# Three moves in a two-layer hybrid kernel: the second even mixer's first factors made in the block ahead, the first norm taken by token tile, the first expert refill issued ahead of the fifth down matrix

### What is the reference?

```
def _rms(x, g, eps=NORM_EPS):
    xf = x.astype(jnp.float32)
    y = xf * lax.rsqrt(jnp.mean(xf * xf, axis=-1, keepdims=True) + eps)
    return (y * g.astype(jnp.float32)).astype(x.dtype)
...
def _chunk_gla(q, k, v, logf):
    ...
    bcum = jnp.cumsum(logf, axis=-2)
    ...
    def step(s, inp):
        qc, kc, vc, bc = inp
        b_last = bc[..., -1, :]
        o_inter = jnp.einsum('bhtd,bhdv->bhtv', qc * jnp.exp(bc), s)
        dec = jnp.exp(jnp.where(incl, bc[..., :, None, :] - bc[..., None, :, :], -jnp.inf))
        attn = jnp.einsum('bhtd,bhsd,bhtsd->bhts', qc, kc, dec)
        o = o_inter + attn @ vc
        s = jnp.exp(b_last)[..., None] * s + jnp.einsum('bhsd,bhsv->bhdv', kc * jnp.exp(b_last[..., None, :] - bc), vc)
        return s, o
...
    h = x
    for layer in range(DEPTH):
        hn = _rms(h, norm_mix[layer])
        if layer % 2 == 0:
            p = jnp.matmul(hn, ev_w_in[j]).astype(jnp.float32)
            ya = _rwkv7_mix(p[..., :RW_IN], ...)
            yb = _hgrn2_mix(p[..., RW_IN:], lb_table[j], hg_norm[j])
            mix = jnp.matmul(jnp.concatenate([ya, yb], axis=-1), ev_w_out[j])
        ...
        h = h + mix.astype(h.dtype)
        ffn = _hmoe(_rms(h, norm_ffn[layer]), ...)
        h = h + ffn.astype(h.dtype)
    return _rms(h, norm_final)
```

### What was edited?

The first norm moves into the first block and goes tile by tile: each tile of x has its own semaphore, and square, root, scaling, transposes and the gain follow as the tile comes in. The first weights are loaded right behind x. In the second mixer the factors of chunk 0 (`minus`, `exps`, `products`) are made in the last chunk of `rwkv_chunks`, the factor S32 of that chunk in another tile, and in `hgrn` the centring of the last RWKV-7 chunk moves behind the differences of chunk 2. In `moe`, of both layers, the first refill of a gate and an up matrix is issued ahead of the fifth expert's down matrix. The bodies of `exps`, `minus` and `products` in `hgrn` go; they are those of the new class.

```diff
@@ -159,15 +159,19 @@
         return self.par[:, c:c + 1]
 
 
-def constants(b):
+def constants(b, m):
 
...
         block = ctx.enter_context(nc.Block())
-        rows_in, rows_zero, x_in = b.sem("rows_in"), b.sem("rows_zero"), b.sem("x_in")
+        rows_in, rows_zero, gain_in, gains_in = (b.sem(x) for x in ("rows_in", "rows_zero", "gain_in", "gains_in"))
+        x_in = [b.sem(f"x{i}_in") for i in range(NT)]
         masks, rows_turned, squared = b.sem("masks"), b.sem("rows_turned"), b.sem("squared")
+        rooted, known, scaled, turned, low_taken, high_taken = (
+            b.sem(f"start_{x}") for x in ("rooted", "known", "scaled", "turned", "low_taken", "high_taken"))
+        gain = b.par[:, PAR_AT["norm_mix"]:PAR_AT["norm_mix"] + KD]
         where = []
         for name, n in PAR_ROWS:
...
+            sp.dma_start(gain, d["norm_mix"][0].rearrange("(p k) -> p k", k=KD)).then_inc(gain_in, 16)
             for i in range(NT):
-                sp.dma_start(b.h[:, i, :], d["x"][0, P * i:P * i + P, :]).then_inc(x_in, 16)
+                sp.dma_start(b.h[:, i, :], d["x"][0, P * i:P * i + P, :]).then_inc(x_in[i], 16)
+            even_load(b, sp, m, 0)
             sp.wait_ge(rows_zero, 1)
             for dst, src in where:
                 sp.dma_start(dst, src).then_inc(rows_in, 16)
+            even_load(b, sp, m, 1)
+            for dst, name in ((m.lora2[0:64, :], "rw_w2"), (m.lora2[64:128, :], "rw_a2"), (m.g2[:, :], "rw_g2")):
+                sp.dma_start(dst, d[name][0]).then_inc(b.sem("even_lora_in"), 16)
 
         @block.gpsimd
         def _(pool):
...
@@ -221,90 +230,76 @@
         def _(act):
             for name in ("norm_mix", "norm_ffn"):
                 at = PAR_AT[name]
-                for layer in range(2):
+                for layer in range(1 if name == "norm_mix" else 0, 2):
                     act.dma_start(b.par[:, at + 8 * layer:at + 8 * layer + 8],
-                                  d[name][layer].rearrange("(p k) -> p k", k=KD)).then_inc(b.sem("gains_in"), 16)
-            act.wait_ge(x_in, 16 * NT)
+                                  d[name][layer].rearrange("(p k) -> p k", k=KD)).then_inc(gains_in, 16)
+
+            def root(i):
+                act.wait_ge(x_in[i], 16)
+                act.wait_ge(squared, i + 1)
+                square_tile(b, i, waste[:, 0, :]).then_inc(squared, 1)
+                act.wait_ge(squared, i + 2)
+                nc.scalar.activation(b.rstd[:, i:i + 1], b.ss[:, i:i + 1], ACT.Sqrt, scale=1.0 / D,
+                                     bias=b.eps[:, 0:1]).then_inc(rooted, 1)
+
+            act.wait_ge(b.sem("pool_steps"), 1)
+            nc.scalar.activation(waste[:, 1, 0:1], b.eps[:, 0:1], ACT.Sqrt).then_inc(squared, 1)
             for i in range(NT):
-                square_tile(b, i, waste[:, i % 2, :]).then_inc(squared, 1)
-                if i % 2:
-                    act.wait_ge(squared, i + 1)
-            act.wait_ge(b.sem("gains_in"), 64)
+                root(i)
+            act.wait_ge(gains_in, 48)
 
         @block.vector
         def _(dve):
             nc.vector.memset(rows[:, :, :], 0.0).then_inc(rows_zero, 1)
+
+            def scale(i):
+                dve.wait_ge(rooted, i + 1)
+                nc.vector.reciprocal(b.rstd[:, i:i + 1], b.rstd[:, i:i + 1]).then_inc(known, 1)
+                dve.wait_ge(known, i + 1)
+                nc.vector.tensor_scalar(m.xn[:, i, :], b.h[:, i, :], b.rstd[:, i:i + 1], None, ALU.mult).then_inc(scaled, 1)
+
+            def take(i):
+                for half in range(2):
+                    dve.wait_ge(turned, 2 * i + half + 1)
+                    nc.vector.tensor_tensor(m.hT[:, 4 * half:4 * half + 4, P * i:P * i + P],
+                                            b.bank[2 * (i % 2) + half].rearrange("p (q s) -> p q s", q=4),
+                                            gain[:, 4 * half:4 * half + 4].rearrange("p (q o) -> p q o", o=1).broadcast_to([P, 4, P]),
+                                            ALU.mult).then_inc(high_taken if half else low_taken, 1)
+
+            scale(0)
+            dve.wait_ge(gain_in, 16)
+            for i in range(1, NT):
+                scale(i)
+                take(i - 1)
+            take(NT - 1)
             dve.wait_ge(rows_turned, 2)
             n = PAR_AT["norm_mix"]
-            nc.vector.tensor_copy(b.par[:, 0:n], b.bank[0][:, 0:n])
-            nc.vector.tensor_copy(b.par[:, P:2 * P], b.bank[1][:, 0:P])
+            nc.vector.tensor_copy(b.par[:, 0:n], b.bank[4][:, 0:n])
+            nc.vector.tensor_copy(b.par[:, P:2 * P], b.bank[5][:, 0:P])
 
         @block.tensor
         def _(pe):
             pe.wait_ge(masks, 1)
             pe.wait_ge(b.sem("pool_steps"), 3)
+            for i in range(NT):
+                pe.wait_ge(scaled, i + 1)
+                if i >= 2:
+                    pe.wait_ge(low_taken, i - 1)
+                    pe.wait_ge(high_taken, i - 1)
+                by_k = m.xn[:, i, :].rearrange("p (q k) -> p k q", k=KD)
+                for half in range(2):
+                    for q in range(4):
+                        last = nc.tensor.transpose(b.bank[2 * (i % 2) + half][:, P * q:P * q + P], by_k[:, 4 * half + q, :],
+                                                   b.ident[:, :])
+                    last.then_inc(turned, 1)
             pe.wait_ge(rows_in, 16 * len(where))
             for i in range(2):
-                nc.tensor.transpose(b.bank[i][:, 0:P], rows[:, i, :], b.ident[:, :]).then_inc(rows_turned, 1)
+                nc.tensor.transpose(b.bank[4 + i][:, 0:P], rows[:, i, :], b.ident[:, :]).then_inc(rows_turned, 1)
 
 
 def square_tile(b, i, waste):
 
     return b.nc.scalar.activation(waste, b.h[:, i, :], ACT.Square, accum_out=b.ss[:, i:i + 1])
-
-
-def norm_into(b, tag, gain_at, xn, hT, first_loads):
...
@@ -384,14 +379,6 @@
     _, c, width = EVEN_LOADS[n]
     w_in = b.dram["ev_w_in"][0].rearrange("(p k) n -> p k n", k=KD)
     sp.dma_start(m.w[:, n % 2, :, 0:width], w_in[:, :, c:c + width]).then_inc(b.sem(f"even_w_in{n % 2}"), 16)
-
-
-def even_first_loads(b, sp, m):
-
-    even_load(b, sp, m, 0)
-    even_load(b, sp, m, 1)
-    for dst, name in ((m.lora2[0:64, :], "rw_w2"), (m.lora2[64:128, :], "rw_a2"), (m.g2[:, :], "rw_g2")):
-        sp.dma_start(dst, b.dram[name][0]).then_inc(b.sem("even_lora_in"), 16)
 
 
 def even_project(b, m):
@@ -748,6 +735,7 @@
     Bt = m.hT[:, 0:4, :]
     Kt = m.hT[:, 4:8, :]
     Yt = m.Yt = m.TMP
+    factors = HgrnFactors(b, m)
     S, SP = (m.rw_state[:, n, :].rearrange("p (j v) -> p j v", j=4) for n in range(2))
     NEW = m.rw_state[:, 2, :].rearrange("p (j v) -> p j v", j=4)
     alpha, beta, k_, r_ = m.EA, m.A, m.K, m.R
...
@@ -968,6 +956,8 @@
                     if f == ("B", 1) and c:
                         act.wait_ge(y_centred, c)
                         nc.scalar.activation(y_squares(m), Yt[:, c - 1, :], ACT.Square).then_inc(y_squared, 1)
+                        if c + 1 == NT:
+                            factors.exps(act, 0)
 
         @block.vector
         def _(dve):
@@ -1010,7 +1000,9 @@
                     four = bank[:, :].rearrange("p (h s) -> p h s", h=4)
                     hs = slice(4 * g, 4 * g + 4)
                     if name == "dS" and c + 1 == NT:
+                        factors.minus(0)
                         variance(c - 1)
+                        factors.products(dve, 0)
                         continue
                     wait_filled(dve, c, f)
                     if name == "dS":
@@ -1068,6 +1060,60 @@
     return nc.vector.tensor_scalar(var, var, 1.0 / 64, RW_LN_EPS, ALU.mult, ALU.add)
 
 
+class HgrnFactors:
+
+
+    def __init__(self, b, m):
+        self.nc, self.m = b.nc, m
+        self.exponent, self.s_exped, self.ke_exped, self.qe_exped = (
+            b.sem(f"hg_{x}") for x in ("exponent", "s_exped", "ke_exped", "qe_exped"))
+        self.s_ready, self.ke_ready, self.qe_ready = (b.sem(f"hg_{x}") for x in ("s_ready", "ke_ready", "qe_ready"))
+
+    def s32(self, c):
+
+        return self.m.EP if c else self.m.R
+
+    def of(self, t, c, size):
+        return t[:, :, P * c:P * c + P].rearrange("p a (n s) -> p a n s", s=size)
+
+    def minus(self, c):
+        m, V = self.m, self.nc.vector
+        places = ((self.s32(c), 64, 31), (m.A, 128, 63)) + (((m.K, 128, 127),) if c + 1 < NT else ())
+        for t, size, place in places:
+            v = self.of(m.CB, c, size)
+            V.tensor_tensor(self.of(t, c, size), v, v[:, :, :, place:place + 1].broadcast_to([P, 4, P // size, size]),
+                            ALU.subtract).then_inc(self.exponent, 1)
+
+    def exps(self, act, c):
+        m, A = self.m, self.nc.scalar
+        for n, (t, size) in enumerate(((self.s32(c), 64), (m.A, 128))):
+            act.wait_ge(self.exponent, 3 * c + n + 1)
+            v = self.of(t, c, size)
+            A.activation(v[:, :, :, 0:size // 2], v[:, :, :, 0:size // 2], ACT.Exp, scale=-1.0).then_inc(self.s_exped, 1)
```

(71 more changed lines are left out.)

### What did one profiled run look like?

One profiled execution on the slowest core, in us unless ns is written; L12 is line 12 of the kernel. 1 busy time (PEld: TensorE's weight loads), 2 busy tenths in 40 slices (PEclk: granted clock), 3 DMA queues, 4 the chain that ended last, 5 costly groups with the idle time before them and its releaser, 6 DMA issues. The chain is left out here.

```text
span 1409.6 us, 21605 instructions
## 1 busy us (share of the span) xinstructions
PE 1192.8 (85%) x9062; PEld 741.5 (53%) x9062; DVE 514.0 (36%) x1064; ACT 298.3 (21%) x564; POOL 144.3 (10%) x219
## 2 busy tenths in 40 slices
PE   5999999997996699777749999999889669977771
PEld 3444444797744576555524444454764457655450
DVE  2257732347513532111131442562461353211114
ACT  2261212215212300000033114601421230000002
POOL 0000000000000222121200000000100022211220
PEclk9999999997798799999979999999999879999996
DMA  4213141003073799999961112121037379999994
GB/s 166 78 43 110 48 156 15 2 1 121 1 297 126 277 415 414 414 417 415 408 227 60 60 60 80 40 75 30 1 120 288 135 280 416 415 416 414 415 396 189
DMA packets 98898, 283.44 MB, mean 201 GB/s; under 512 B 36249, under 2 KB 37392, under 8 KB 82418
## 3 DMA queue, kind: packets, MB, share of 16 engines
q1 hardware_dynamic: 89522, 261.05, 47.7%
q0 software_dynamic: 7552, 16.80, 3.3%
q10 hardware_dynamic: 1728, 4.21, 0.8%
HBM read 264.98 MB, written 25.43 MB: 206 GB/s over the span
## 5 line engine op out<-in xcount | busy, mean ns | idle before, releaser
L1773 PE MATMUL psum<-ring,work 128*64 128x128 f32 x3328 | 206.6, 278 | 59.4 <-issue 45.4
L1773 PEld LDWEIGHTS psum<-ring,work 128*64 128x64 f32 x3328 | 185.6, 139 | 103.8 <-issue 76.6
L2448 PE MATMUL psum<-ring,work 128*128 128x512 f32 x448 | 192.8, 592 | 0.0
L501 PE MATMUL psum<-ring,work 128*128 128x512 f32 x416 | 179.4, 593 | 1.6 <-PEq L262 1.0
L2448 PEld LDWEIGHTS psum<-ring,work 128*128 128x128 f32 x448 | 85.0, 190 | 106.7 <-issue 106.7
L501 PEld LDWEIGHTS psum<-ring,work 128*128 128x128 f32 x416 | 78.9, 190 | 100.5 <-issue 99.7
L1865 ACT ACTIVATE work<-psum 128x128 f32<-128x128 f32 x62 | 17.2, 278 | 407.9 <-PE psum L1773 407.9
L1783 PE MATMUL psum<-ring,work 128*64 128x512 f32 x416 | 98.5, 594 | 2.7 <-DVE work L2047 2.2
L1383 PE MATMUL psum<-work 128*128 128x512 f32 x192 | 85.2, 593 | 3.5 <-PEq L1098 1.8
L2058 DVE COPY work<-psum 128x512 f32<-128x512 f32 x62 | 42.9, 691 | 95.2 <-PE psum L1783 95.2
L2047 DVE COPY work<-psum 128x128 f32<-128x128 f32 x64 | 18.6, 291 | 139.1 <-PE psum L1778 139.0
(11 more groups left out here) (543 smaller groups left out, 1458.1 us busy)
## 6 DMA issues: line engine op xcount, KB each, us to landing
ring<-in_moe_w_gate SPq DMA_DIRECT2D x52, 1024.0 KB, 23.3
ring<-in_moe_w_up SPq DMA_DIRECT2D x52, 1024.0 KB, 23.2
ring<-in_moe_w_down SPq DMA_DIRECT2D x52, 1024.0 KB, 23.4
work<-in_od_w_in SPq DMA_DIRECT2D x8, 2048.0 KB, 8.0
work<-in_ev_w_in SPq DMA_DIRECT2D x7, 2048.0 KB, 8.0
work<-in_moe_w_gate SPq DMA_DIRECT2D x12, 1024.0 KB, 23.7
work<-in_moe_w_down SPq DMA_DIRECT2D x12, 1024.0 KB, 24.3
work<-in_moe_w_up SPq DMA_DIRECT2D x12, 1024.0 KB, 23.9
```

The lines of the kernel that those rows point to most:

```text
L501: last = nc.tensor.matmul(bank, w[:, k, P * jj:P * jj + P], m.hT[:, k, :], start=(k == 0), stop=(k == KD - 1))
L1773: last = nc.tensor.matmul(bank[WIN * f:WIN * f + WIN, 0:P], x[:, k, :], w[:, k, P * f:P * f + P], start=(k == 0), stop=(k == KD - 1))
L2448: last = nc.tensor.matmul(bank, w[:, k, P * j:P * j + P], m.hT[:, k, :], start=(k == 0), stop=(k == KD - 1))
```

### What were the times without the change?

| what | value |
|---|---|
| time, median of 3 runs | 1410.39 us (1399.63 to 1411.17) |
| the profiled execution: its own time, its span | 1411.5 us, 1409.6 us |
| busy share of PE, DVE, ACT, POOL | 85%, 36%, 21%, 10% |
| granted TensorE clock over the span | 0.949 |
| DMA over the span | 283.44 MB, mean 201 GB/s |
| DMA while the experts run, in most slices | 414 to 418 GB/s |
| x moved, in 1 us slices from 3 to 8 us | 339, 400, 397, 401, 352 GB/s |
| first four scalings (128x1024, VectorE) | 2.74 us |
| one read of PSUM with the gain (128x512, VectorE) | 0.75 us |
| table load of ScalarE | 1.28 us each |
| first `weights` products on TensorE, from 337.78 | 2.38 us |
| `products` of chunk 0 on VectorE | four of 0.42 us, one of 0.69 |
| end of the first expert's up product, layer 0 | 476.93 us |
| the fifth down matrix issued, then the first refill | 479.02, 479.45 us |
| next refill issued (a down matrix) | 490.80 us |

### Faster or slower?

The edit saved 0.58% of the run time.

The changed kernel takes 1396.96 us (median of 20 runs, 1391.71 to 1404.11); the kernel before, on the same chips, 1404.19 us (20 runs, 1399.63 to 1411.72). The ratio is 0.9942 with a 95% interval of 0.9924 to 0.9960, which is 8.1 us off 1404.19 (5.6 to 10.7); the two medians themselves lie 7.2 us apart. The forecast was 1400.5 us, which is 9.8 us off the 1410.4 us first measured for the kernel before. The two profiled executions lie further apart: spans of 1409.6 and 1390.9 us, 18.7 us, with mean granted clocks of 0.949 and 0.955.

The account below looks back on a forecast made before the run. It took TensorE's wait for x and then VectorE's pace to bound the start, VectorE the second mixer, and later posts the refill. 8.3 + 1.3 + 0.2 = 9.8 us off 1410.4 gave 1400.5 us, between 1393 and 1406.

Parts of the forecast that it names:

- the same sum: Whole kernel: 8.3 (start) + 1.3 (second mixer) + 0.2 (experts) = 9.8 us off the time before.
- The start: First norm: work begins per tile of x instead of after all of x; first projection matmul sooner, 8.3 us off.
- The 17.2 us given for the first matmul: Start: four tiles at some 2.4 us of VectorE from 6.5 give 16.2; parameter copies and block's end make 17.2.
- The first weights: Start: loaded behind x and not after the block, they should be in by 12 us.
- The second mixer: VectorE's 13.6 us stretch to the second tile's mask gets 1.3 us shorter, although TensorE begins 3.6 us sooner.
- 1.7 and 0.7 were forecast: Second mixer, given back by VectorE: 1.7 us waiting for TensorE's first weights, 0.7 for a square centring no longer hides.
- 1.9 and 2.0 taken out: Second mixer, removed from VectorE's stretch: one set of differences (1.9 us) and one of products (2.0 us).
- The experts' refill: Experts, both layers: refill goes out some 2.5 us sooner, but mostly idle time moves forward; 0.2 us gained in all.
- The way to a slower kernel: Table load and refill traffic hit last state products and gathers; norm reloads tables, 2.56 us a tile; near 1414 us.

### Why was the prediction right?

The forecast was 1400.5 us, 9.8 us less than the 1410.4 us first measured for the kernel before. The change took 8.1 us (5.6 to 10.7) off, to 1396.96 us, from a kernel before that measured 1404.19 us over more runs. The main cause is the start: the first projection matmul came at 16.50 us in place of 25.48, and with only the new first block in place the kernel took 0.9962 (0.9937 to 0.9987) of the time before. By a fit of all timed runs against their mean granted clock (0.92 us for each 0.001) that is 6.7 ± 1.1 us less at equal clock, of 9.3 ± 0.9 us for the whole change. The forecast time lies 3.5 us above the one measured, and two errors stand behind that which partly cancel: the base of 1410.4 us, a median of 3 runs, was 6.2 us above the median of 20, and the gain was put too large. From 1404.19 the same sum gives 1394.4 us, 2.6 below the time measured.

**The start, forecast 8.3 us.** The mechanism is as forecast: VectorE works through the tiles from 7.0 to 15.9 us, TensorE is busy from the first matmul on, and the block of the second mixer starts 8.5 us sooner. The 17.2 us given for the first matmul fits the three profiles with the new start and early loads, 16.50, 16.9 and 17.5 us. The term was still too large, on the side of the kernel before: the prediction took its 25.48 us from one profile, and the old start with its loads in place gave 24.6 and 23.8 us in the two other profiles. The means of the two sets of three lie 7.7 us apart, against 8.3 forecast and 6.7 ± 1.1 measured. Most of the distance between 25.48 and 23.8 stands in the reads of PSUM in the old norm, which follow TensorE's transposes. In the profile before they came like this:

```profile
19.79 0.69 ACT L279 ACTIVATE ring<-psum,par 128x512 f32<-128x512 f32 x1 [4.41 <-PE psum L305]
21.49 0.69 ACT L279 ACTIVATE ring<-psum,par 128x512 f32<-128x512 f32 x1 [1.02 <-PE psum L305]
23.20 0.69 ACT L279 ACTIVATE ring<-psum,par 128x512 f32<-128x512 f32 x1 [1.02 <-PE psum L305]
24.49 0.69 ACT L279 ACTIVATE ring<-psum,par 128x512 f32<-128x512 f32 x1 [0.60 <-PE psum L305]
```

and in the profile of a kernel with the same start, with only the first refill moved, like this:

```profile
19.33 0.69 ACT L279 ACTIVATE ring<-psum,par 128x512 f32<-128x512 f32 x1 [4.41 <-PE psum L305]
21.03 0.69 ACT L279 ACTIVATE ring<-psum,par 128x512 f32<-128x512 f32 x1 [1.00 <-PE psum L305]
21.91 0.69 ACT L279 ACTIVATE ring<-psum,par 128x512 f32<-128x512 f32 x1 [0.20 <-PE psum L305]
22.80 0.69 ACT L279 ACTIVATE ring<-psum,par 128x512 f32<-128x512 f32 x1 [0.21 <-PE psum L305]
```

Eight transposes, the work between two of these reads, take 1.7 us at first and 0.88 later, and the step comes near 24 us in one run and near 21 in the other. The Trainium skill, "TensorE: Matmul & The Clock Gate", Part 1, says that TensorE runs at 1.2 GHz when cold and at 2.4 GHz once warm, and that how much work runs cold at a kernel's start differs from run to run. The two profiles agree in the rates, 1.7 us against 0.88, and in the moving step; but the granted clock reads 1.00 throughout, so that this step is one of the clock is not shown.

**The first weights, forecast to be in by 12 us.** They were no limit: 1 MB was in at 12.3 us. This is not a side matter: with the tile-wise norm but the loads behind the block, the first matmul waited 7.31 us for weights, started at 22.5 us at half rate, and the kernel's time was not told apart from the one before, 1.0001 (0.9973 to 1.0030). With early loads and the old norm the first matmul came at 25.9 us in the one profile taken. Each of the two parts needs the other.

**The second mixer, forecast 1.3 us.** VectorE's stretch to the second mask fell from 13.60 to 12.25 us, 1.35 less, with new waits of 1.70 and 0.69 us where 1.7 and 0.7 were forecast. The sum itself was loose: 1.9 and 2.0 taken out less 1.7 and 0.7 given back is 1.5, not 1.3. The stretch was 13.59 or 13.60 us in all five profiles with the unchanged mixer, whatever the clock did in it, and 12.25 and 12.33 us in the changed kernel and in the one with this part alone. With this part alone the kernel took 0.9995 (0.9974 to 1.0016) of the time before, and 1.3 ± 1.1 us less at equal clock.

**The experts' refill, forecast 0.2 us.** It went out 2.4 us sooner behind the first expert's up product, and no gain is told from zero: the next refill came 13.87 us behind that product both before and after, and the queue merely stood idle ahead of it, with a DMA share of 0.17 in place of 0.86. With this part alone the kernel took 1.0012 (0.9985 to 1.0038) of the time before, and at equal clock 0.0 ± 1.2 us less. None of the runs can tell the forecast 0.2 us from nothing.

**The way to a slower kernel.** The prediction feared a table load of ScalarE for each square and root of the first norm, and a delay of the last state products by the moved exponentials. ScalarE did not reload its table between squares and roots: one load stands ahead of all eight. The Trainium skill, "ScalarE: Activation LUTs", section "What ACT_TABLE_LOAD costs", gives about 1283 ns for a load by itself; the trace has 1.28 us. The exponentials moved into the RWKV-7 block ended at 320.4 us, ahead of the last state copy at 321.04. The state copies of that block's end stand where they stood: the one at 274.77 us before and the one at 266.23 after are both 58.19 us ahead of the mixer's start. So the moved work delayed nothing there.

**What the prediction left out.** It put nothing for the granted clock in the mixer. With the mixer unchanged, five profiles took from 35.2 to 43.3 us for it, by how long TensorE ran at 1.2 GHz. The two profiled executions lie 18.7 us apart for two reasons: 8.5 us are the start, and 9.7 us arose in the mixer. Of those 9.7 us, 1.35 us up to the second mask are traced to the moved work. Another 8.5 us match the clock lost (one less the granted clock, summed over the mixer), which was 17.0 us before and 8.5 after: the last spell at 1.2 GHz ended at 372 us before and at 343 after. That the change shortens the spell as a rule is not borne out: the mean clock is 0.9494 over 44 runs of the kernel before and 0.9498 over 20 of the changed one, and the kernel with the mixer's part alone gained no more than 1.3 ± 1.1 us at equal clock. What sets the length of the spell stays open.

### What carries over to other kernels?

Follow a head start to the next thing that can end its wait before counting it: a norm that is ready early needs its weights early too. Here the early norm alone was worth 1.5 ± 1.2 us of 6.7, and the early loads alone did not bring the first matmul forward. Where a transfer is posted earlier but the next one hangs on compute, the gain is idle time of the queue; look at the DMA share just ahead of that next post. And where times spread by 12 us from run to run, compare one profile with another by stretches and by the clock of each, and take the total from many times of both kernels.

### What did the runs show of the hardware?

At the start of the second mixer TensorE idled for 5.55 us in the kernel before and 1.97 us in the changed one, and in every one of the eight profiles the granted clock fell to 1.2 GHz in the mixer, in one spell or two. It fell without an idle time of that length too: with transposes added to fill the first gaps, it fell between 335 and 336 us, behind gaps of 1.27 and 1.33 us with 1.30 us of work between them. For the unchanged mixer the clock lost ranged from 10.2 to 18.8 us and the mixer's length from 35.2 to 43.3 us. Behind the mixer the eight profiles agree within 3.1 us (1030.4 to 1033.5), and between the first matmul and the mixer within 2.6 us (306.8 to 309.4); the mixer itself ranges from 33.5 to 43.3 us.

With the tile-wise norm but late weights, the idle wait at the start cost twice: 7.31 us of idle time, and then matmuls at 1.2 GHz until 26 us. The first matmul stood 2.9 us ahead of the one in the kernel before, and the mixer only 1.1 us.
